# Two more input tiles in the scan's fill, roots on compact rows, another order of the opening, and the norms' first rows half a tile early

**Trace summary.** The page is one execution under the profiler, slowest core; times in us unless marked ns, Lnnn a source line. Parts: engine busy times, 40 slices in busy tenths (PEclk is TensorE's granted clock), DMA queues, the critical chain, the costliest instruction groups (busy, mean ns, idle before and its releaser), DMA issues.

```text
span 1912.3 us, 27928 instructions
## 1 busy us (share of the span) xinstructions
PE 1648.5 (86%) x11176; PEld 1435.0 (75%) x11176; DVE 1126.7 (59%) x1608; ACT 765.9 (40%) x1084; POOL 129.1 (7%) x177
## 2 busy tenths in 40 slices
PE   3788899987879997888898986949999999899995
PEld 1767787865769986867787764849999877777894
DVE  0656665547665545745665557555455677787654
ACT  0343333333344434333233341324434566676442
POOL 3011101002020000010111002000000000000000
PEclk9979999989989998968999988959999999999998
DMA  9422534451345554403333331216465788899651
GB/s 319 127 88 88 163 125 152 140 156 66 104 158 181 190 181 137 143 23 109 114 113 112 112 111 44 92 48 195 144 198 167 264 296 304 277 309 306 211 180 52
DMA packets 217376, 301.21 MB, mean 158 GB/s; under 512 B 8443, under 2 KB 172896, under 8 KB 217120
## 3 DMA queue, kind: packets, MB, share of 16 engines
q1 hardware_dynamic: 210032, 286.28, 46.2%
q0 software_dynamic: 4240, 11.42, 2.0%
q10 hardware_dynamic: 2976, 1.73, 0.3%
HBM read 297.83 MB, written 1.57 MB: 157 GB/s over the span
## 4 chain that ended last, share of the span: by engine, by line
PE 61%; DVE 13%; ACT 5%; DMA 5%; issue 4%; ACTq 0%; SPq 0%; DVEq 0%
PE PS L847 9%; PE PS L849 8%; PE PS L848 8%; DVE WL L1765 4%; DMA WRING<-in_exp_w_in 4%; PE PS L1182 3%; PE PS L1184 3%; PE PS L1183 3%; PE PS L1007 2%; PE PS L1010 2%; ACT WH L1428 2%; PE PS L960 2%; PE PS L1337 1%; PE PS L1338 1%; PE PS L1339 1%
## 5 line engine op out<-in xcount | busy, mean ns | idle before, releaser
L1765 DVE TENSOR_TENSOR WL<-WRING,WH 128x1024 fp32r<-128x1024 f32 (+2 forms) x426 | 477.0, 1157 | 364.0 <-ACT WH L1428 360.6
L1428 ACT ACTIVATE WH<-WRING 128x1024 fp32r<-128x1024 f32 (+2 forms) x426 | 409.1, 1001 | 562.6 <-PE PS L849 288.1
L847 PE MATMUL PS<-HTH,WH 128*128 128x256 f32 x1568 | 467.5, 298 | 30.6 <-DVE WL L1774 10.4
L849 PE MATMUL PS<-HTH,WL 128*128 128x256 f32 x1568 | 450.9, 288 | 0.0
L848 PE MATMUL PS<-HTL,WH 128*128 128x256 f32 x1568 | 450.4, 287 | 0.0
L847 PEld LDWEIGHTS PS<-HTH,WH 128*128 128x128 f32 x1568 | 305.5, 195 | 53.0 <-issue 41.1
L848 PEld LDWEIGHTS PS<-HTL,WH 128*128 128x128 f32 x1568 | 306.4, 195 | 1.2 <-issue 0.5
L849 PEld LDWEIGHTS PS<-HTH,WL 128*128 128x128 f32 x1568 | 304.5, 194 | 0.0
L1924 DVE TENSOR_TENSOR YS<-PS,LEVEL 128x512 fp32r<-128x512 f32 x112 | 77.3, 690 | 53.8 <-PE PS L1007 51.2
L1555 ACT ACTIVATE FM<-PS 128x512 fp32r<-128x512 f32 x96 | 57.4, 598 | 127.4 <-PE PS L1010 127.4
L1337 PE MATMUL PS<-WH,XGH 128*128 128x512 f32 (+1 forms) x240 | 91.2, 380 | 2.8 <-DVE WL L1765 2.6
(11 more groups left out here) (392 smaller groups left out, 2636.3 us busy)
## 6 DMA issues: line engine op xcount, KB each, us to landing
WRING<-in_exp_w_in SPq DMA_DIRECT2D x70, 1024.0 KB, 5.4
WRING<-in_w_ada SPq DMA_DIRECT2D x48, 1024.0 KB, 5.4
WRING<-in_w_in SPq DMA_DIRECT2D x42, 1024.0 KB, 6.0
WRING<-in_exp_w_out SPq DMA_DIRECT2D x40, 1024.0 KB, 5.2
WRING<-in_ffn_w_in SPq DMA_DIRECT2D x22, 1024.0 KB, 5.2
WRING<-in_exp_w_in SPq DMA_DIRECT2D x20, 768.0 KB, 4.6
WRING<-in_ffn_w_out SPq DMA_DIRECT2D x11, 1024.0 KB, 4.9
WRING<-in_w_o SPq DMA_DIRECT2D x8, 1024.0 KB, 4.9
```

Source lines behind the costliest of these rows:

```text
L847: mm(out, h[:, kb, c], hi[:, kb, :], start=kb == 0, stop=False)
L849: last = mm(out, s[:, kb, c], hi[:, kb, :], start=False, stop=kb == k - 1)
L1428: fn(half_view(WH, m % 2, n, half), half_view(WRING, n % RING, n, half), ACT.Copy).then_inc(hi_ready, 2)
L1765: tt(half_view(WL, m % 2, n, half), half_view(WRING, n % RING, n, half), half_view(WH, m % 2, n, half).bitcast(F32), ALU.subtract).then_in ...
```

**Starting point.**

| what | value |
|---|---|
| median of three runs | 1915.71 us (1905.18 to 1917.38) |
| the profiled execution | 1914.12 us, span 1912.3 us |
| TensorE busy | 1648.5 us, 86% of the span |
| VectorE / ScalarE / GpSimd busy | 1126.7 / 765.9 / 129.1 us |
| chain that ended last | TensorE 61%, VectorE 13%, ScalarE 5%, DMA 5%, issue 4% |
| 1200 to 1246 us (output projection, second layer) | TensorE busy 44.29 us, granted clock 1.00 |

**Task.**

```python
mod = silu(c) @ w_ada + b_ada                 # six vectors of 1024 per layer and token group
h = x * (1 + scale1) + shift1
proj = h @ w_in                               # 5504 columns: RWKV part, Hyena part, two gates
kk = kk * rsqrt(max(sum(kk*kk, per head), 1e-24))
y = scan_forward(...) + scan_backward(...)    # RWKV-7 state recurrence, 8 heads of 64
y_n = (y - mean) * rsqrt(var + GN_EPS)        # per head
y_a = (y_n * gn_w + gn_b + bonus) * g         # bonus: sum per head of r * k * r_k, times v
for n in range(2):                            # Hyena, long convolution through a DFT of 256
    z = gates[n] * (irfft(rfft(z) * kf[n]) + skip[n] * z)
merged = sigmoid(g_a) * (y_a @ w_pa) + sigmoid(g_b) * (z @ w_pb)
x = layer_norm(ALPHA * x + gate1 * (merged @ w_o))
x = layer_norm(ALPHA * x + gate2 * ffn(x * (1 + scale2) + shift2))   # dense, then 8 experts
```

**Patch.**

- Opening: input tiles 0 and 1 are loaded ahead of the last two of the eight `ada` tiles and split there; the constants, the parameters and the transposes of X come behind the sixth `ada` tile. The scan's masks arrive as bytes and need no cast.
- Scan: the fill also takes the products of tiles 19 and 20; their mixing stays behind the scan. The sines of the Hyena filters move among the input tiles 2 to 4.
- Roots: sums per head are written as 16 equal rows per head (32 rows per block of two heads), the root and the reciprocal run on 128x256 instead of 128x1024, and TensorE spreads the result to the heads.
- Gating: from GpSimd to ScalarE (scale and shift) and VectorE (bonus and gate), between the two convolutions.
- Convolutions: the four spectrum products are no longer added in pairs by VectorE; TensorE accumulates all four in the inverse DFT.
- Norms: the last tile of the output and down projections runs all of the first token group, then all of the second, and VectorE takes the first group's rows when its half is done.

The diff, cut to its core:

```diff
-    return {"c_ident": f4(np.eye(P)), "c_tri": f4(tri), "c_dft": f4(dft), "c_masks": f4(masks), "c_level": f4(level),
+    return {"c_ident": f4(np.eye(P)), "c_tri": f4(tri), "c_dft": f4(dft), "c_masks": masks.astype(np.uint8), "c_level": level.astype(np.uint8),
...
         sched.append(("ada", 0, j))
-        sched += [("row", 0, j)] if j else [("row", 0, j), ("bias",)]
-    sched += [("line", 0), ("consts",), ("turn", 0), ("params", 0), ("col", 0), ("barrier",)]
+        sched += {0: [("bias",)], EARLY - 1: [("consts",), ("params", 0), ("first_turn",), ("row", 0, 0)],
+                  EARLY: [("row", 0, 1)]}.get(j, [])
+    sched += [("line", 0), ("turn", 0), ("col", 0), ("barrier",)]
...
 
-        sched += [("in", l, i) for i in range(5)] + [("keys", l), ("in", l, 5), ("key_norms", l), ("in", l, 6)]
+        sched += [("in", l, i) for i in range(3)] + [("sine", l, 0), ("in", l, 3), ("sine", l, 1), ("in", l, 4), ("keys", l)]
+        sched += [("in", l, 5), ("key_norms", l), ("in", l, 6), ("kk_scale", l)]
         sched += [("values", l), ("in", l, 7), ("wprep", l), ("barrier",)]
...
-        gaps = ([2] * 10 + [4], [2, 1, 2, 1, 2, 1, 2, 1, 2, 1, 1])[l]
-        for i in range(8, FILL_TO):
+        gaps = ([2] * 12 + [0], [2, 1, 2, 1, 2, 1, 2, 1, 2, 1, 1, 0, 0])[l]
+        for i in range(8, HELD_TO):
             after = {p: [] for p in range(pieces)}
-            after[7].append((1, ("mix", l, i)))
...
-        fill[-1][1].extend((2 + q, ("split", l, FILL_TO + q // 4, q % 4)) for q in range(8))
...
-        rest = [[("part", l, i, 0, 1), ("later", l, i)] for i in range(FILL_TO, 22)]
-        sched += [("barrier",), ("sine", l, 0), ("gn", l, 0), rest[0][0], ("sine", l, 1), rest[0][1], ("gn", l, 1),
-                  ("filter", l, 0), rest[1][0], ("filter", l, 1), ("gn", l, 2), rest[1][1],
-                  ("turn_z", l), ("filter", l, 2), ("gn", l, 3), ("filter", l, 3)]
-        sched += [("conv", l, 0), ("conv", l, 1)]
+        sched += [("barrier",), ("gn", l, 0), ("filter", l, 0), ("gn", l, 1), ("later", l, 19), ("gn", l, 2), ("filter", l, 2)]
+        sched += [("gn", l, 3), ("later", l, 20), ("turn_z", l), ("filter", l, 1), ("filter", l, 3)]
+        sched += [("conv", l, 0), ("gating", l), ("conv", l, 1)]
...
+        order = list(range(NT))
+        order[EARLY:ADA_HEAD + 2] = [ADA_HEAD, ADA_HEAD + 1] + order[EARLY:ADA_HEAD]
+        ring_no = {n: q for q, n in enumerate(order)}
...
+            def first_turn():
+
+                pe.wait_ge(ev("params_read"), 1)
+                for g in range(G):
+                    turn_x(g)
+
...
+            def head_rows(src, which, bank):
+
                 for b in range(4):
+                    last = mm(PS[32 * b:32 * b + 32, bank, 0:TOK], HEAD[:, which, 48:80], src[:, b, :], start=True, stop=True)
+                return last
+
+            def head_spread(bank):
+
+                for b in range(4):
+                    for hh in range(2):
+                        one = IDENT[:, 32 * b + 16 * hh:32 * b + 16 * hh + 1].broadcast_to([P, HD])
+                        last = mm(PS[HD * hh:HD * hh + HD, bank + b // 2, (b % 2) * TOK:(b % 2 + 1) * TOK], one, NRM[:, :],
+                                  start=True, stop=True)
+                return last
+
+            def kk_scale(l):
+                pe.wait_ge(ev("kk_dve"), 4 * l + 3)
+                head_spread(2).then_inc(ev("kk_norm"), 1)
...
-                        out = PS[:, 2 + g, b * P:(b + 1) * P]
-                        mm(out, PAB[:, g, 0, b * P:(b + 1) * P], DFT[:, 4, :], start=True, stop=False)
-                        last = mm(out, PAB[:, g, 1, b * P:(b + 1) * P], DFT[:, 5, :], start=False, stop=True)
+                        out, c = PS[:, 2 + g, b * P:(b + 1) * P], slice(b * P, (b + 1) * P)
+                        mm(out, PAB[:, g, 0, c], DFT[:, 4, :], start=True, stop=False)
+                        mm(out, CT1[:, g, c], DFT[:, 4, :], start=False, stop=False)
+                        mm(out, PAB[:, g, 1, c], DFT[:, 5, :], start=False, stop=False)
+                        last = mm(out, CT2[:, g, c], DFT[:, 5, :], start=False, stop=True)
...
+                ends = kb0[0] + k == nk
+                work = [(j, g) for g in range(G) for j in range(k)] if ends else [(j, g) for j in range(k) for g in range(G)]
+                for j, g in work:
+                    t, b = slice(g * T, (g + 1) * T), kb0[1] + j
+                    for c in range(2):
+                        out = PS[:, 4 + 2 * g + c, :]
+                        w_ = slice(c * 512, (c + 1) * 512)
+                        f, e_ = kb0[0] + j == 0, kb0[0] + j == nk - 1
+                        mm(out, hi[:, b, t], h[:, j, w_], start=f, stop=False, skip_group_check=True)
+                        mm(out, lo[:, b, t], h[:, j, w_], start=False, stop=False, skip_group_check=True)
+                        last = mm(out, hi[:, b, t], s[:, j, w_], start=False, stop=e_, skip_group_check=True)
+                    if ends and (j, g) == (k - 1, 0):
+                        last.then_inc(ev("rows_done"), 1)
+                kb0[0] += k
+                kb0[1] += k
                 last.then_inc(tile_done, 1)
...
-                make_hi(number["ada", l, j, 0] + 2)
+                make_hi(number["in", l, j, 0])
...
             def key_norms(l):
-                dve.wait_ge(ev("kk_norm"), l + 1)
-                ts(TMP2[:, :, :].rearrange("p (a b) t -> p a (b t)", a=2), PS[:, 2:4, :], 1e-24, None, ALU.max)\
-                    .then_inc(ev("kk_dve"), 1)
-                steps.wait_for(ev("kk_dve"), 3 * l + 2)
+                dve.wait_ge(ev("kk_norm"), 2 * l + 1)
+                ts(NRM[:, :], PS[:, 2, 0:TOK], 1e-24, None, ALU.max).then_inc(ev("kk_dve"), 1)
+                dve.wait_ge(ev("kk_root"), l + 1)
+                dve.reciprocal(NRM[:, :], NRM[:, :]).then_inc(ev("kk_dve"), 1)
+                steps.wait_for(ev("kk_dve"), 4 * l + 3)
+
+            def kk_scale(l):
+                dve.wait_ge(ev("kk_norm"), 2 * l + 2)
+                two = lambda x: x.rearrange("p (a b) t -> p a (b t)", a=2)
+                tt(two(KK[:, :, :]), two(KK[:, :, :]), PS[:, 2:4, :], ALU.mult).then_inc(ev("kk_dve"), 1)
+                steps.wait_for(ev("kk_dve"), 4 * l + 4)
 
...
-                dve.wait_ge(ev("kk_root"), l + 1)
-                steps(dve.reciprocal(TMP2[:, :, :], TMP2[:, :, :]))
-                steps.wait()
-                tt(KK[:, :, :], KK[:, :, :], TMP2[:, :, :], ALU.mult).then_inc(ev("kk_dve"), 1)
-                steps.wait_for(ev("kk_dve"), 3 * l + 3)
...
+                elif part == 1:
+                    dve.wait_ge(ev("gn_ps"), 5 * l + 3)
+                    ts(NRM[:, :], PS[:, 2, 0:TOK], GN_EPS, None, ALU.add).then_inc(ev("gn_dve"), 1)
+                    tt(TMP3[:, :, :], RW[:, 0:4, :], KS, ALU.mult).then_inc(ev("gn_dve"), 1)
+                    dve.wait_ge(ev("gn_act"), 5 * l + 3)
+                    dve.reciprocal(NRM[:, :], NRM[:, :]).then_inc(ev("gn_dve"), 1)
+                    steps.wait_for(ev("gn_dve"), 6 * l + 4)
...
-                    dve.reciprocal(TMP2[:, :, :], TMP2[:, :, :]).then_inc(ev("gn_dve"), 1)
+                    dve.wait_ge(ev("gn_ps"), 5 * l + 5)
+                    tt(two(YT[:, :, :]), two(YT[:, :, :]), PS[:, 2:4, :], ALU.mult).then_inc(ev("gn_dve"), 1)
+
+            def gating(l):
+
+                dve.wait_ge(ev("gn_act"), 5 * l + 5)
+                steps.wait()
+                steps(tt(YT[:, :, :], YT[:, :, :], BONUS[:, :, :], ALU.add))
+                steps.wait()
+                tt(YT[:, :, :], YT[:, :, :], GATE[:, :, :], ALU.mult).then_inc(ev("ya"), 1)
 
...
                     steps(tt(PAB[:, g, 0, :], zr, kr, ALU.mult))
-                    steps(tt(CT1[:, g, :], zi, ki, ALU.mult))
+                    steps(stt(CT1[:, g, :], zi, -1.0, ki, ALU.mult, ALU.mult))
                     steps(tt(PAB[:, g, 1, :], zr, ki, ALU.mult))
-                    steps(tt(CT2[:, g, :], zi, krb, ALU.mult))
-                    steps.wait()
-                    steps(tt(PAB[:, g, 0, :], PAB[:, g, 0, :], CT1[:, g, :], ALU.subtract))
-                    tt(PAB[:, g, 1, :], PAB[:, g, 1, :], CT2[:, g, :], ALU.add).then_inc(ev("spectrum"), 1)
+                    tt(CT2[:, g, :], zi, krb, ALU.mult).then_inc(ev("spectrum"), 1)
                     steps.wait_for(ev("spectrum"), i * 2 + g + 1)
...
-                if w == 0:
-                    last_tile = number["o", l, 3, 0]
-                else:
-                    last_tile = number["down", l, 10, 0] if l % 2 == 0 else number["down", l, 5, ORDER[-1]]
-                dve.wait_ge(tile_done, last_tile + 1)
                 dve.wait_ge(ev("gate_rows"), l * 2 + w + 1)
 
...
-                steps(tt(gb, PS[:, 4 + 2 * g:6 + 2 * g, :], gb, ALU.mult))
+                if g == 0:
+                    rows_in(l, w, 0)
...
+                if g == 0:
+                    rows_in(l, w, 1)
...
+            def rows_in(l, w, g):
+
+                if g == 0:
```

(104 more changed lines are left out.)

138 lines of the change are left out of this document (54 added, 84 removed).

**Estimate beforehand.** TensorE was taken to bound most of the kernel. Opening 8.5, scan through convolutions 11 for both layers, and norms 3 summed to 22 us off 1915.7: 1893 us, range 1874 to 1909.

**Effect.** New time over old: 1.0086, so slower.

The changed kernel took 1923.33 us (median of ten runs, 1916.28 to 1937.91), the kernel before 1908.78 us beside it: a ratio of 1.0086 (95% interval 1.0061 to 1.0111). It is slower. The profiled execution took 1924.33 us.

A forecast was written before the change was run, and what follows sets the result against it.

The forecast's parts named there:

- the stretch behind the scan: Scan's end to the convolution: 11.6 us of products a layer go, but perhaps 8 come back as the norm's chain loses cover.
- perhaps 8 come back before the convolution: Behind the scan: of the 11.6 us a layer of products moved away, perhaps 8 us return before the convolution.
- the loss of cover: Behind the scan: without the products of tiles 19 and 20 the norm's chain loses its cover, so perhaps 8 come back.
- the compact roots shorten idle stretches only: Roots behind the scan: their smaller form was held to shorten idle stretches only, with no time of its own in the sum.
- The scan: Each layer's scan: 11.6 us of products of tiles 19 and 20 move in, making it 8 to 10 us longer.
- The strongest way to the other side: Stretch behind the scan stays bound by VectorE and ScalarE, gives back only 2 us a layer; 8 us slower, about 1924.
- The opening: Start to first product: reordered loads and splits start it near 57 to 58 us instead of 66.09, 8 to 9 off.
- The convolutions: Spectrum without its two last additions, gating off GpSimd: about 5 us a layer, and 1 to 2 in the second convolution.
- The norms: Rows half a tile early take VectorE's 1.69 us wait off twice, 3 us; two norms behind the feed-forward gain nothing.

**Why the prediction was wrong.**

The forecast was 22 us faster (1893 us); the change made the kernel 0.86% slower.

**The main cause: the new order of the stretch between the scan and the first convolution.** In the changed kernel each layer needs 44 to 45 us from the scan's last matmul to the first convolution (43 us before, with two more tiles' products in it). With the same instructions in another order (both filters' products ahead of the root's spread, the mixes of tiles 19 and 20 ahead of the filter copies, the spread last) it needs 27 to 29 us, and the whole kernel took 1882.09 us, 0.9866 of the kernel before, instead of 1.0086. The order of the change runs bonus, filter transforms, root spread, scale and shift, tile mix, transposes, second filter and its transforms one behind the other, though the second filter needs no value of the others; it only shares two accumulator banks with the root. TensorE waited 5.5 and 5.9 us at a time, was idle for 18 us of each layer's stretch instead of 8, and the granted clock over the stretch was 0.77 and 0.73 instead of 1.00 and 0.94.

**The step that failed** was the stretch behind the scan: the 11.6 us of products go, and "perhaps 8 come back before the convolution". It allowed 3.6 us for the loss of cover, from no row, and put the new order of steps at nothing: "the compact roots shorten idle stretches only" is all that it says of them. The stretch grew by 1.4 and 2.5 us instead of falling by 8. Two parts make that up. The kernel before with the move of the two tiles alone gave 13.1 and 11.9 us back there, so the tiles' time does come back. The new steps in their new order then took 14.4 us a layer more; the other order, at 27 to 29 us, shows that it was the order and not the steps that took it. Over both layers the stretch is 20 us of the miss; the scans are 8 us and the convolutions 7 to 8. I had the new list of steps in front of me and did not walk TensorE's order through it, wait by wait. The Trainium skill says in "TensorE: Matmul & The Clock Gate", section "Step-by-step: what each phase is for", that matmuls stay in program order; the trace agrees: in the second layer the second filter's product was free to run from 1150.66 us on, when VectorE had read the two banks that it writes, but TensorE stood idle till the transposes ahead of it in the list began at 1155.24 us, and ran it behind them at 1158 us.

**The scan.** I expected 8 to 10 us a layer more for two tiles of 5.8 us, a part of them hidden in the scan's gaps. It was 21.7 and 4.6 us in the changed kernel, and 24.8 and 4.2 us with the move alone: 13 to 14.5 us on the mean, more than the tiles' 11.6. The direction was right, the hiding was not, and the term was too small by 4 to 6 us a layer. In the first layer TensorE's busy time in the scan rose by 15.9 us, at a granted clock of 0.93 instead of 0.95, and its idle time by 6 us; why the idle time rose was not tried. Over all eight traces of this case the scans with the two tiles are on the mean 21 us longer in the first layer and 9 us in the second. The move alone comes out at 1.0001 of the kernel before: what the scan pays, the stretch behind gives back.

**The strongest way to the other side** named in the prediction was a stretch bound by its VectorE and ScalarE chain that gives too little back, with 1924 us. That is near the time measured, by luck in part, for the reason is only half as named: it was not the missing cover. With the two tiles' products back in that place the changed kernel was still slower than before (1.0053), with a stretch of 59 us; with their products run there a second time it grew by 6 to 7 us. In both, more than half of the cover put into the new chain was added to its length.

**The opening** was right: 8.4 us off, for 8 to 9 expected. The row was copied at 49.12 us instead of 51.96, and the first product started 8.57 us later, where it had been 14.13, because the parameters, the casts of the masks and the transposes of X no longer stood in between.

**The convolutions** gave 3.0 and 2.5 us a layer for the 6 to 7 expected. The additions are gone from VectorE, but the gating that came from GpSimd put two passes of 1.2 us on VectorE between the convolutions, and TensorE runs twice the matmuls in the inverse transform. The split of this between the two was not tried.

**The norms** were right: the norm behind the output projection is 2.0 us shorter in the first layer (last matmul to the next product 17.57 us before, 15.61 us after), 2.4 us in the second up to its transposes, 3 us expected in sum; of those behind the feed-forward, expected to gain nothing, one gained 0.3 us and the other lost 0.3 us. **The input tiles ahead of the scan** I had left out: the steps moved in there made tiles 0 to 7 3.1 and 4.9 us longer, with new waits of TensorE for the sines (1.1 us) and a spread of 1.95 us. Left out too was a gain behind them: the second layer's weight preparation took 11.12 us at a granted clock of 1.00, where it had taken 19.57 us at 0.50. All six traces of the change's code show 11.1 us there; in the first layer three of them do, and the changed kernel's own does not (19.00 us at 0.55). What raises the clock there was not tried.

**What to carry to other kernels.**

When a change rewrites the order of a stretch of short steps on several engines, walk the new list per engine and ask at each step of the in-order engine what it waits for; a step without a need for the long chain belongs ahead of it, also when all that ties it to the chain is a buffer that both write. Taking filler out of a stretch shortens it only if the filler, not the chain, set its length, and both must be read in the new order. Test the parts apart: here the part that looked riskiest was neutral, and a reordering of the rest turned a loss of 0.9% into a gain of 1.3%.

**What the runs showed that was not expected.**

- The order that let TensorE wait also cost it clock. In the changed kernel the stretch ran at a granted clock of 0.77 and 0.73, with matmuls at the lower of its two levels (1.2 instead of 2.4 GHz) behind waits of 5.5 and 5.9 us: one filter took 3.72 us. In the other order, with waits of at most 3.1 us, it ran at 1.00 and 0.94, and two filters took 3.70 us. The Trainium skill tells in "TensorE: Matmul & The Clock Gate", section "HAM oscillation — how this bites in real kernels", of a kernel whose matmuls fall back to the lower rate at each wait for data; the traces of the changed kernel agree, with waits for VectorE and ScalarE in the place of DMA. But the longest wait alone does not tell the clock: with only the second filter's product and transforms moved ahead of the spread, no wait was over 4.0 us and the clock was 0.78 and 0.71, while the kernel before had a wait of 5.3 us in the first layer's stretch and ran it at 0.92.
- The same product pieces cost the two scans very different amounts (24.8 and 4.2 us with the move alone). The granted clock moved the same way (0.95 and 0.90 before, 0.93 in both scans of the changed kernel); how much of the difference it makes was not measured. One scan of unchanged code also came out at 292.27 us where four other traces of it have 271 to 276, so single scans are to be read with care.
- The same kernel's executions differ by 1% (1916 to 1938 us for the changed one), so a difference of less than half a per cent, as between the changed kernel and the one with the tiles put back, was read from the stages and not from the total.
